# Prompt's routing moved into the latents' recurrence, and the latents' GELU as one activation

### Which function is being tuned?

```python
def rglru_dir(xc, w_a, b_a, w_i, b_i, lam, h0, reverse):
    r = sigmoid(blockdiag(xf, w_a) + b_a); ig = sigmoid(blockdiag(xf, w_i) + b_i)
    log_a = -LRU_C * r * softplus(-lam)
    a = exp(log_a)
    bterm = sqrt(-expm1(2.0 * log_a)) * ig * xf
    ...
    _, h = associative_scan(_lin_combine, (a, bterm), axis=1)

# trunk_layer
    q, k, v, xr, xg, ga, gr = split(rmsnorm(x) modulated @ w_in)
    rnn = rglru forward + rglru backward of dwconv(xr)
    a_out = attn @ w_attn_o
    r_out = (rnn * gelu(xg)) @ w_rnn_o
    mix = (sigmoid(ga) * a_out + sigmoid(gr) * r_out) @ w_out

# peer, per chunk of 128 tokens, 8 heads
    s = einsum('chpd,hpnd->chpn', q, sub_keys)          # two sides of 128 keys
    st, it = top_k(s, 16)                               # per side
    cand = st[:, :, 0, :, None] + st[:, :, 1, None, :]  # 256 pair sums
    best, pos = top_k(cand, 16)
    eidx = take_along_axis(it0 * 128 + it1, pos)        # expert ids
    g = softmax(best)
    act = gelu(einsum('chkd,cd->chk', u_tab[eidx], x))
    out = einsum('chk,chkd->cd', g * act, v_tab[eidx])
```

### What was edited?

The prompt's loop keeps only the top 16 of the sides. `serve` in the latents' recurrence first hands out eight items, one per head, each with the pair sums, the expert places and the ids; the last also computes the softmax differences. The GELU of the latents' gate becomes one activation of ScalarE, from PSUM, issued behind the roots of the block before; VectorE's two operations for it go, in the latents only. The factor 0.5 goes with them. In the latents' blocks the serving in the middle is 0 items in blocks 0 to 4 and 3 in blocks 5 to 7, where it was 1. ScalarE's two decay tanh of a latents' block come ahead of its four exponentials.

```diff
--- before.py
+++ after.py
@@ -1198,13 +1198,19 @@
                 def gelu_tanh(j):
                     act.wait_ge(cub_ready, LB * ph + j + 1)
                     run(featT[:, j, 0:N], featT[:, j, 0:N], ACT.Tanh, scale=GELU_C * GELU_S).then_inc(gtanh_ready, 1)
-                gelu_square(0)
-                gelu_tanh(0)
+                def gelu(j):
+
+                    u = full((ph, "xg", j))
+                    run(featT[:, j, 0:N], u[:, 0:N], ACT.Gelu_apprx_tanh).then_inc(gtanh_ready, 1)
+                    act.drain().then_inc(bank_free[bank[(ph, "xg", j)]], 1)
+                if ph:
+                    gelu(0)
+                else:
+                    gelu_square(0)
+                    gelu_tanh(0)
                 for j in range(LB):
                     B = LB * ph + j
                     lt, la, le, lth, lti = lru_rows(ph, j)
-                    if ph and j + 1 < LB:
-                        gelu_square(j + 1)
                     if ph and j:
 
                         act.wait_ge(lru_done, B)
@@ -1223,24 +1229,31 @@
                             u = u[:, N:2 * N]
                         run(lti[d][:, 0:N], u, ACT.Tanh, scale=0.5,
                             bias=half_b[:, (2 + d) * LB + j:(2 + d) * LB + j + 1]).then_inc(bank_free[bank[key]], 1)
-                    for d in range(2):
+                    def decay_tanh(d):
                         i = d * LB + j
                         key = (ph, "gate", j, 2 * d + 1 if ph or d == 0 else 2)
                         act.wait_ge(bank_free[bank[key]], use[key])
-
                         chain.mark(run(lth[d][:, 0:N], lt[d][:, 0:N], ACT.Tanh, scale=sp[:, 7, i:i + 1], bias=sp[:, 7, i:i + 1]))
+                    if ph:
+                        for d in range(2):
+                            decay_tanh(d)
+                    for d in range(2):
+                        i = d * LB + j
+                        if ph == 0:
+                            decay_tanh(d)
                         chain.mark(run(la[d][:, 0:N], lt[d][:, 0:N], ACT.Exp, scale=sp[:, 5, i:i + 1], bias=sp[:, 5, i:i + 1]))
                         run(le[d][:, 0:N], lt[d][:, 0:N], ACT.Exp, scale=sp[:, 6, i:i + 1], bias=sp[:, 6, i:i + 1])\
                             .then_inc(e2_ready, 1)
-                    if j + 1 < LB:
-                        if ph == 0:
-                            gelu_square(j + 1)
+                    if ph == 0 and j + 1 < LB:
+                        gelu_square(j + 1)
                         gelu_tanh(j + 1)
                     for i in [j] if ph else [j - 1, j] if j % 2 else []:
                         _, _, le, _, _ = lru_rows(ph, i)
                         for d in range(2):
                             act.wait_ge(w_ready, 2 * (LB * ph + i) + d + 1)
                             run(le[d][:, 0:N], le[d][:, 0:N], ACT.Sqrt, scale=0.25).then_inc(root_ready, 1)
+                    if ph and j + 1 < LB:
+                        gelu(j + 1)
                     i = j + 1 - (LB - NKV)
                     if ph and 0 <= i < NKV:
                         u = full((ph, "v", i))
@@ -1549,13 +1562,15 @@
 
             gelu0 = [False]
 
-            HEADS_IN_LOOP = 3
-            LEFT0 = PH - HEADS_IN_LOOP
+            LEFT0 = PH
 
             def route0(h):
 
+                best_sums(0, h)
                 experts(0, h, h + 1)
                 ids(0, h, h + 1)
+                if h == PH - 1:
+                    best_diffs(0)
 
             def serve(n):
 
@@ -1836,17 +1851,19 @@
                     link(V.scalar_tensor_tensor(y[:, 0:N - 1], u[:, 1:N], w[3], y[:, 0:N - 1], ALU.mult, ALU.add))
                     free((ph, "xr", j))
                     dve.drain().then_inc(xc_ready, 1)
-                    g, f = full((ph, "xg", j)), featT[:, j, 0:N]
-                    dve.wait_ge(sq_ready, B + 1)
-                    V.scalar_tensor_tensor(f, f, 1.0 / GELU_C, g[:, 0:N], ALU.add, ALU.mult).then_inc(cub_ready, 1)
+                    if ph == 0:
+                        g, f = full((ph, "xg", j)), featT[:, j, 0:N]
+                        dve.wait_ge(sq_ready, B + 1)
+                        V.scalar_tensor_tensor(f, f, 1.0 / GELU_C, g[:, 0:N], ALU.add, ALU.mult).then_inc(cub_ready, 1)
                     serve(1)
 
                 def gelu_out(j):
                     B = LB * ph + j
-                    g, f = full((ph, "xg", j)), featT[:, j, 0:N]
-                    dve.wait_ge(gtanh_ready, B + 1)
-                    link(V.scalar_tensor_tensor(f, f, 1.0, g[:, 0:N], ALU.add, ALU.mult))
-                    free((ph, "xg", j))
+                    if ph == 0:
+                        g, f = full((ph, "xg", j)), featT[:, j, 0:N]
+                        dve.wait_ge(gtanh_ready, B + 1)
+                        link(V.scalar_tensor_tensor(f, f, 1.0, g[:, 0:N], ALU.add, ALU.mult))
+                        free((ph, "xg", j))
                     i = j - (LB - NKV)
                     if ph and i >= 0:
                         rope((ph, "k", i), kT[:, i, 0:N], final_row)
@@ -1868,7 +1885,9 @@
                         dve.wait_ge(state_ready, 2 * j + 2)
                     link(V.tensor_tensor(lt[0][:, 0:N], lt[0][:, 0:N], lt[1][:, 0:N], ALU.add))
                     f = featT[:, j, 0:N]
-                    link(V.scalar_tensor_tensor(f, lt[0][:, 0:N], 0.5, f, ALU.mult, ALU.mult))
+                    if ph:
+                        dve.wait_ge(gtanh_ready, B + 1)
+                    link(V.scalar_tensor_tensor(f, lt[0][:, 0:N], 1.0 if ph else 0.5, f, ALU.mult, ALU.mult))
                     dve.drain().then_inc(lru_done, 1)
 
                 LAG = 0 if ph else 2
@@ -1886,7 +1905,7 @@
                         V.scalar_tensor_tensor(le[d][:, 0:N], le[d][:, 0:N], 1.0, lth[d][:, 0:N],
                                                ALU.add, ALU.mult).then_inc(w_ready, 1)
                         mark(V.scalar_tensor_tensor(lti[d][:, 0:N], lti[d][:, 0:N], 1.0, y, ALU.add, ALU.mult))
-                    serve(1)
+                    serve(1 if ph == 0 else 3 if j >= 5 else 0)
                     if j + 1 < LB:
                         gelu_out(j + 1)
                     chain.wait()
@@ -2020,12 +2039,6 @@
                         topk(-1, hp, scores0[:, hp, :])
                         if hp + 1 in ada_after:
                             add_bias(ada_after[hp + 1])
-                        if hp % 2:
-                            best_sums(0, hp // 2)
-                            if hp // 2 < HEADS_IN_LOOP:
-                                route0(hp // 2)
-                        if hp == HP - 1:
-                            best_diffs(0)
                         continue
                     if hp == 0:
                         rows(FIRST_BESIDE)
```

### Where does the old version spend its time?

How to read it: one execution, slowest core, us unless ns; L and a number is a source line. 1 busy time by engine, 2 the same in 40 slices (tenths; PEclk the granted TensorE clock), 3 DMA queues, 4 the chain that set the end, 5 groups by cost and what they waited for, 6 DMA issues and landing times.

```text
span 2401.0 us, 21809 instructions
## 1 busy us (share of the span) xinstructions
PE 1722.7 (72%) x6720; PEld 1066.3 (44%) x6720; DVE 1880.0 (78%) x3982; ACT 501.9 (21%) x1271; POOL 1038.8 (43%) x1028
## 2 busy tenths in 40 slices
PE   5798879999888998961326666599999995000285
PEld 4788734544365466530113334466566664000131
DVE  3642779756895576899999998888787977999955
ACT  2632226510042001110015565700000000000010
POOL 0000001146433443435756775344344456777574
PEclk8899889999999999985557777899999998555599
DMA  9797824469745875867989999699999999999997
GB/s 343 256 308 261 261 88 140 140 234 370 280 142 200 299 270 198 306 211 288 409 332 346 410 392 345 197 359 411 413 409 412 411 411 411 409 410 410 354 409 302
DMA packets 290092, 753.71 MB, mean 314 GB/s; under 512 B 21801, under 2 KB 133177, under 8 KB 288441
## 3 DMA queue, kind: packets, MB, share of 16 engines
q0 software_dynamic: 147456, 536.94, 58.8%
q1 hardware_dynamic: 142520, 215.39, 25.4%
HBM read 740.93 MB, written 11.31 MB: 313 GB/s over the span
## 4 chain that ended last, share of the span: by engine, by line
DVE 41%; PE 18%; DMA 17%; POOL 9%; issue 7%; ACT 3%; PEld 2%; SPq 1%; DVEq 0%; POOLq 0%; PEldq 0%; ACTq 0%
DMA attn<-in_peer_u_dram,eidx 7%; PE bank L831 6%; DVE big L1602 5%; DVE attn L1602 4%; PE pair L831 4%; DMA ring_more<-in_peer_u_dram,eidx 4%; DVE work L1602 3%; PE bank L1015 3%; POOL work L2194 3%; POOL big L2194 2%; POOL attn L2194 2%; DMA ring_more<-in_peer_v_dram,eidx 2%; DVE ring_more L1602 2%; PE bank L1063 2%; ACT work L1135 2%
## 5 line engine op out<-in xcount | busy, mean ns | idle before, releaser
L1063 PE MATMUL bank<-big,work 128*128 128x512 f32 x176 | 107.0, 745 | 365.5 <-ACT work L1135 263.0
L831 PE MATMUL bank<-big 128*128 128x512 f32 (+1 forms) x1120 | 340.8, 464 | 33.1 <-DVEq L1470 19.8
L2194 POOL DMA_INDIRECT h_all<-in_peer_u_dram,eidx x109 | 122.1, 1120 | 529.0 <-DVEq L2063 322.0
L831 PE MATMUL pair<-big 128*128 128x128 f32 (+1 forms) x1216 | 333.5, 431 | 10.5 <-issue 9.0
L1108 PE MATMUL bank<-h_all,big 128*128 128x512 f32 x608 | 267.9, 597 | 5.3 <-DMA h_all<-in_peer_v_dram 5.3
L831 PEld LDWEIGHTS bank<-big 128*128 128x128 f32 x1120 | 184.0, 202 | 183.7 <-issue 177.4
L831 PEld LDWEIGHTS pair<-big 128*128 128x128 f32 x1216 | 185.8, 195 | 144.2 <-issue 142.0
L2194 POOL DMA_INDIRECT attn<-in_peer_u_dram,eidx x166 | 163.2, 983 | 165.7 <-DVE dots L1602 100.1
L1063 PEld LDWEIGHTS bank<-big,work 128*128 128x128 f32 x176 | 37.2, 229 | 421.9 <-issue 389.7
L1108 PEld LDWEIGHTS bank<-h_all,big 128*128 128x128 f32 x608 | 180.6, 297 | 88.4 <-DMA h_all<-in_peer_v_dram 6.0
L1602 DVE CUSTOM_DVE_ANT_0 attn<-attn,pair 128x1024 f32<-128x1024 f32 x166 | 199.5, 1218 | 22.5 <-DMA attn<-in_peer_u_dram,eidx 20.2
(11 more groups left out here) (319 smaller groups left out, 3100.4 us busy)
## 6 DMA issues: line engine op xcount, KB each, us to landing
big<-in_w_in_dram SPq DMA_DIRECT2D x44, 1024.0 KB, 9.4
h_all<-in_peer_v_dram SPq DMA_DIRECT2D x76, 512.0 KB, 6.8
big<-in_w_ada_dram SPq DMA_DIRECT2D x24, 1024.0 KB, 9.3
big<-in_peer_w_q_dram SPq DMA_DIRECT2D x16, 1024.0 KB, 8.2
gf_row<-in_peer_v_dram SPq DMA_DIRECT2D x26, 512.0 KB, 6.7
work<-in_peer_v_dram SPq DMA_DIRECT2D x26, 512.0 KB, 6.8
big<-in_w_rnn_o_dram SPq DMA_DIRECT2D x8, 1024.0 KB, 6.6
big<-in_w_attn_o_dram SPq DMA_DIRECT2D x8, 1024.0 KB, 7.4
```

The costliest lines, as they stand in the source:

```text
L831: last = nc.tensor.matmul(u[:, 0:n], w[:, k, col:col + P], src[:, k, 0:n], start=(k == 0), stop=(k == KD - 1))
L1063: last = nc.tensor.matmul(psum[i][:, :], diag[:, (n - 1) % DIAGS, :], ring[r][:, i * 512:(i + 1) * 512], start=(k == first_by_tensor[c]), ...
L2194: g.indirect_dma_start(dst, None, ins["peer_" + table][0], bass.IndirectOffsetOnAxis(ap=eidx[:, c, k:k + 1], axis=0)).then_inc(landed, 16)
```

### What were the times without the change?

| | before |
|---|---|
| time, median of 3 | 2406.46 us (2405.51 to 2408.01) |
| the profiled execution | 2402.87 us, its span 2401.0 us |
| PE busy | 1722.7 us, 72% |
| DVE busy | 1880.0 us, 78% |
| ACT busy | 501.9 us, 21% |
| POOL busy | 1038.8 us, 43% |
| DMA | 753.71 MB, mean 314 GB/s |

### What did the forecast say?

The prediction took TensorE to bound the kernel around the latents' recurrence. Its sum was -16 us (idle time and slow clock) + 10 (waits for the convolution) + 1 (rows put off), about -5 us: 2401 us, range 2391 to 2409 us.

### Faster or slower?

Run time stayed within half a per cent, up by 0.39%.

The changed kernel takes 2415.62 us (median of 6 runs, 2413.49 to 2420.3) where the kernel before takes 2405.99 us (6 runs, 2403.84 to 2408.01): a ratio of 1.0039, 95% interval 1.0027 to 1.0052. It is slower by 9.6 us.

What follows compares the result with a forecast made beforehand.

Steps and rivals of the forecast that it cites:

- TensorE is the bound around the recurrence; its idle time of 13.2 us ahead of it goes, and about 3 us of slow clock.: Ahead of the latents' recurrence: TensorE's 13.2 us of waiting goes, with most of 3 us of slow clock, 16 us gained.
- The blocks with routing need 25 us of VectorE, and TensorE loses its head start by the third or fourth.: Recurrence's first four blocks: about 14 us of routing each, 25 us on VectorE, against 17.3 us per block on TensorE.
- TensorE then waits 8 to 10 us for the convolution, so that 6 of the 16 us remain.: From the recurrence's third or fourth block: TensorE waits 8 to 10 us; some 6 of 16 us remain at its end.
- The slow clock was counted once, as a gain.: TensorE's 32 records after the idle time: 16.81 us instead of 13.9, about 3 us, most of which was to go.
- One table load of ScalarE more per block, beside VectorE's scan, for nothing.: Latents' recurrence: ScalarE gets one more table load per block, beside VectorE's scan; no cost entered in the sum.
- The GELU gives VectorE 11 us back.: Latents' recurrence: 16 VectorE operations of 0.69 us for the GELU go, 11 us.
- The strongest way to the other side: After the recurrence: six rows served next delay the merge; all 16 us given back and 8 more, 2414 us; slower 0.17.
- the 1 us that the sum had for two rows put off: Before the prompt's GELU of dots: two rows put off come back, mostly beside matmuls; +1 in the sum.

### Why was the prediction wrong?

The forecast was 2401 us, 5 us faster; measured were 9.6 us more than before. The main cause of the outcome: the change moves about 36 us of VectorE's work into the first four blocks of the latents' recurrence. TensorE, which bounds the kernel there, begins 16.6 us earlier, but every block of VectorE that is longer than TensorE's 17.2 us uses up some of that. Blocks 1 to 3 take VectorE 77.9 us where TensorE needs 51.6, 26 us more and not 16.6, so TensorE comes to wait for VectorE, first for the convolutions and then for the rope of the first key unit, and is 4.1 us late where it was 16.6 us early. With the routing put back alone the kernel took 2405.85 us (before: 2406.93 us in the same runs), and with the pair sums put back alone, 24 us of the 36, it took 2397.03 us (before: 2407.81 us).

- *TensorE is the bound around the recurrence; its idle time of 13.2 us ahead of it goes, and about 3 us of slow clock.* Right. Its first gates came 16.6 us earlier, at 321.61 us for 338.19 us.
- *The blocks with routing need 25 us of VectorE, and TensorE loses its head start by the third or fourth.* Right, with 0.8 to 1.3 us more for a block: blocks 1 to 3 took 25.8, 25.8 and 26.3 us, and TensorE waited for three convolutions, the first time at 375.61 us.
- *TensorE then waits 8 to 10 us for the convolution, so that 6 of the 16 us remain.* This is the step that failed. The waits for the convolution were 10.2 us, nearly as said. A second wait was left out: in block 5 TensorE's next unit needs the PSUM bank of the first key unit, which VectorE frees only in its rope, late in the block. With the head start gone TensorE stood 8.7 us there (2.4 us before the change), until 447.90 us. The source has it: the units k(0) and xr(7) have the same bank. With the three rows that the change serves ahead of that rope put behind it, the wait was 5.3 us, and the kernel took 2411.79 us.
- *The slow clock was counted once, as a gain.* It came back behind both long waits, of 7.0 us for a convolution and of 8.7 us for the rope. Up to 447.90 us TensorE loses 16.5 us in additional waits for VectorE (18.9 for 2.4), 1.1 us in one for ScalarE and 2.1 us with slow gates (5.71 for 3.60 us), 19.7 us together, where its two starting times show a loss of 20.7 (16.6 us ahead, then 4.1 us behind); 1 us is left over. The next 32 records took 16.66 us instead of 13.97, which makes the delay 6.8 us instead of 4.1.
- *One table load of ScalarE more per block, beside VectorE's scan, for nothing.* Wrong place. The additional load stands between the decay tanh and the exponentials, on the path from one block's end to the next block's weights. With the table loaded early, by a small Exp behind each GELU, the kernel took 2412.57 us, about 3 us less by the medians, and the stretch from TensorE's first gates to its start behind the key unit took 122.3 us instead of 126.3.
- *The GELU gives VectorE 11 us back.* This is not where the loss came from: with the old form put back alone the kernel took 2418.28 us (2416.35 to 2419.57), which overlaps the changed kernel's 2413.49 to 2420.3 us.
- *The strongest way to the other side: VectorE ends its recurrence after TensorE's four gate units, which delays the merge, 2414 us.* That the head start is given back whole came true. That the time came close is luck, as it did not come by that way: VectorE's recurrence ended at 505.9 us, and nothing waited behind the four gate units: they ran from 485.45 to 513.16 us and the next unit followed at once.

What follows behind the recurrence carried the delay on and added a little: 6.8 us at 485 us, 7.6 us at the first softmax maximum, 8.8 us at the merge, 9.6 us in the medians. The last 3 us were not tried apart, and the 1 us that the sum had for two rows put off cannot be told from them. The delay at the four gate units goes with the time in the other kernels too. With the pair sums put back they began 9.2 us earlier than before the change and the time was 10.8 us less; with the whole routing put back, 0.8 and 1.1 us less; with the old GELU alone put back, 12.4 and 11.4 us more.

The additional table load can be read from the timeline of ScalarE in the changed kernel's block 4:

```profile
419.42 1.53 ACT L1135 ACTIVATE work<-work,sp 128x512 f32<-128x512 f32 x2
...
420.96 1.28 ACT L1135 ACT_TABLE_LOAD   x1
...
422.26 2.93 ACT L1135 ACTIVATE work<-work,sp 128x512 f32<-128x512 f32 x4
```

The first row is the two decay tanh, the last the four exponentials. Before the change the six ran in one row of 4.33 us with no load between them.

### What carries over to other kernels?

Where two engines work in lockstep, a head start of one is worn down in each round by what the other's period is longer, so compare the periods block by block, not the sums. Move only as much as removes the idle time: with 24 of the 36 us left in the prompt's loop TensorE waited there no longer either, and the kernel took 2397.03 us (before: 2407.81 us in the same runs). Its blocks of 19.9 to 20.3 us were still longer than TensorE's 17.2, but by about 3 us each and not 9, and TensorE did not wait for a convolution. Before counting on an engine's running ahead, list which PSUM bank each of its coming units takes and which instruction frees it, and after adding a function of ScalarE look for where the table loads went.

### What did the runs show of the hardware?

After its 8.7 us of idle time TensorE came back at the lower of its two clocks, and the same units took 2.7 us more. The changed kernel's windows around that moment (the columns: stretch, its us, then busy PE, PEld, DVE, ACT and POOL, PEclk, DMA share, GB/s):

```profile
436.00:447.80 11.80, 3.20 (x15) 2.47 (x13) 10.44 (x17) 9.78 (x12) 4.49 (x4) 0.80 0.43 129
447.90:452.50 4.60, 4.60 (x6) 2.02 (x7) 4.40 (x5) 0.00 (x0) 0.00 (x0) 0.50 0.64 232
452.50:464.50 12.00, 12.00 (x29) 5.26 (x28) 7.09 (x11) 0.00 (x0) 1.88 (x2) 0.97 0.45 135
```

The granted clock is 0.50 in the 4.6 us behind the wait, 1.2 GHz, and 0.97 in the 12 us after. A shorter wait, of 5.23 us in the kernel with the pair sums put back, was followed by the same: a clock of 0.50 in the first 4.6 us, and 32 records in 16.64 us. What such a wait costs beyond its length is not one figure. The 32 records took 13.97 us before the change, behind a wait of 2.4 us, and 16.66 us behind 8.70 us, but 15.44 us behind the 6.20 us of the kernel with the table loaded early. The eight records of the gates, 3.60 us with no wait ahead, took 3.70 us behind 2.34 us and 5.71 us behind 7.01 us, and 6.65 us behind 7.00 us with the table loaded early. So waits of 5.2 to 8.7 us cost 1.5 to 3.1 us beyond their length here, and those of 2.4 us next to nothing.

Between the tanh that end at 420.95 us and the exponentials that begin at 422.26 us in the changed kernel, 1.31 us pass, 1.28 us of them the table load. The Trainium skill, page "ScalarE: Activation LUTs", section "What ACT_TABLE_LOAD costs", gives about 1283 ns for the load and about 1380 ns for a drain with it, some 2.66 us for a switch. The load agrees; the total does not, and the measurement decides: no second 1.38 us were paid in this place.
